# Storing each 1 MB weight slab of an eight-core hybrid layer as two halves of 1024 columns

**Profiler page.** How to read it: one execution, slowest core, us unless ns; L and a number is a source line. 1 busy time by engine, 2 the same in 40 slices (tenths; PEclk the granted TensorE clock), 3 DMA queues, 4 the chain that set the end, 5 groups by cost and what they waited for, 6 DMA issues and landing times.

```text
span 883.3 us, 15770 instructions; the slowest of 8 cores (861.0 to 883.3 us)
## 1 busy us (share of the span) xinstructions
PE 798.6 (90%) x5709; PEld 553.9 (63%) x5709; DVE 424.2 (48%) x972; ACT 258.5 (29%) x420; POOL 57.4 (6%) x64
## 2 busy tenths in 40 slices
PE   0779999888897999999999999999999996999785
PEld 0436666544575686776777787677777783777321
DVE  1233453546758587686334354344455656333101
ACT  4444332366766112112113222222322211111100
POOL 3000010022211000000000000000000013400000
PEclk9979999988999788888889999999999998799876
DMA  8999999899988798898999998999899999999995
GB/s 261 341 343 340 329 322 341 289 337 342 344 279 264 247 313 282 296 330 265 342 349 283 322 325 295 343 344 344 279 338 350 328 308 305 304 344 348 322 323 202
DMA packets 39211, 277.45 MB, mean 314 GB/s; under 512 B 4752, under 2 KB 5088, under 8 KB 5856
## 3 DMA queue, kind: packets, MB, share of 16 engines
q1 hardware_dynamic: 37728, 272.91, 92.0%
q0 software_dynamic: 1264, 3.53, 1.3%
q10 hardware_dynamic: 144, 0.02, 0.0%
HBM read 276.17 MB, written 0.26 MB: 313 GB/s over the span
## 4 chain that ended last, share of the span: by engine, by line
PE 74%; DMA 8%; DVE 7%; ACT 4%; issue 3%; DVEq 2%; ACTq 2%; POOL 1%; SPq 0%; POOLq 0%
PE bank L722 13%; PE bank L924 12%; PE bank L926 12%; PE bank L925 12%; DMA raw_late<-weights 3%; PE bank L907 3%; PE bank L709 3%; PE bank L908 3%; PE bank L909 3%; DMA xs<-tokens 2%; PE bank L757 2%; DMA raw<-weights 2%; PE bank L700 2%; PE bank L747 2%; PE bank L742 2%
## 5 line engine op out<-in xcount | busy, mean ns | idle before, releaser
L924 PE MATMUL bank<-h_hi,w_hi 128*128 128x512 f32 (+1 forms) x512 | 195.9, 383 | 0.4 <-DVE w_lo L1304 0.4
L925 PE MATMUL bank<-h_lo,w_hi 128*128 128x512 f32 (+1 forms) x512 | 192.6, 376 | 0.0
L926 PE MATMUL bank<-h_hi,w_lo 128*128 128x512 f32 (+1 forms) x512 | 192.6, 376 | 0.0
L1055 ACT ACTIVATE w_hi<-raw 128x1024 fp32r<-128x1024 f32 x72 | 76.1, 1057 | 249.3 <-PE bank L926 134.4
L1304 DVE TENSOR_TENSOR w_lo<-raw,w_hi 128x1024 fp32r<-128x1024 f32 x72 | 87.7, 1224 | 120.2 <-ACT w_hi L1055 119.7
L924 PEld LDWEIGHTS bank<-h_hi,w_hi 128*128 128x128 f32 x512 | 102.5, 200 | 14.3 <-issue 4.4
L926 PEld LDWEIGHTS bank<-h_hi,w_lo 128*128 128x128 f32 x512 | 101.7, 199 | 10.7
L925 PEld LDWEIGHTS bank<-h_lo,w_hi 128*128 128x128 f32 x512 | 101.9, 199 | 10.1
L722 PE MATMUL bank<-raw,h_own 128*32 128x512 f32 x600 | 74.5, 622 | 0.5 <-DMA raw<-weights 0.5
L709 PE MATMUL bank<-raw,small 128*32 128x256 f32 x512 | 35.2, 414 | 32.1 <-DMA raw<-weights 32.1
L907 PE MATMUL bank<-h_hi,w_hi 128*128 128x512 f32 x128 | 54.3, 424 | 0.0
(11 more groups left out here) (266 smaller groups left out, 1022.8 us busy)
## 6 DMA issues: line engine op xcount, KB each, us to landing
raw<-weights SPq DMA_DIRECT2D x213, 1024.0 KB, 13.6
b_state<-weights SPq DMA_DIRECT2D x23, 1024.0 KB, 12.4
raw_late<-weights SPq DMA_DIRECT2D x16, 1024.0 KB, 12.6
xs<-tokens SPq DMA_DIRECT2D x4, 1024.0 KB, 13.4
a_state<-weights SPq DMA_DIRECT2D x4, 1024.0 KB, 9.7
e_state<-rows POOLq DMA_DIRECT2D x5, 256.0 KB, 8.5
e_state<-level_masks_b POOLq DMA_DIRECT2D x1, 448.0 KB, 8.9
b_state<-decay_weights POOLq DMA_DIRECT2D x6, 64.0 KB, 10.5
```

The lines of the kernel that those rows point to most:

```text
L924: pe.matmul(dst, hi, h_hi[:, kt, first_slot:SLOTS], start=kt == 0, stop=False)
L925: pe.matmul(dst, hi, h_lo[:, kt, first_slot:SLOTS], start=False, stop=False)
L926: mm = pe.matmul(dst, lo, h_hi[:, kt, first_slot:SLOTS], start=False, stop=kt == KT - 1)
L1055: act.activation(w_hi[half][:, :], w[:, half * (UNIT // 2):(half + 1) * (UNIT // 2)], ACT.Copy).then_inc(hi_done, 1)
```

**Starting point.**

- measured, median of 3: 886.04 us (884.6 to 886.31)
- profiled execution: time, span of the slowest core: 884.82 us, 883.3 us
- spans of cores 0 to 3, of cores 4 to 7: 861.0 to 868.7 us, 881.4 to 883.3 us
- TensorE (PE) busy: 798.6 us, 90%
- VectorE, ScalarE, GpSimd busy: 48%, 29%, 6%
- DMA packets: 39211, 277.45 MB, mean 314 GB/s
- of these under 8 KB: 5856
- issue to landing of a slab in `raw`, median of 213: 13.6 us
- ScalarE's split (L1055) waiting for a slab: 89.0 us, 12 times
- matmuls of L709 waiting for a slab: 32.1 us, 5 times

**Task.**

```python
D_MODEL = 2048; SEQ = 256; CTX_LEN = 256
h_x = rms_norm(x, norm_g) * (1 + scale) + shift          # scale, shift, gate = silu(c) @ w_ada + b_ada
a_q, a_i, a_ff, a_fb, a_g, b_q, b_k, b_v, b_rf, b_rb, b_g, m_a, m_b = split(h_x @ w_in)
...                                                      # gated scans over latents and context
y = sigmoid(m_a) * (o_a @ w_pa) + sigmoid(m_b) * (o_b @ w_pb)
return rms_norm(x + gate * (y @ w_out), final_norm_g)
```

**Modification.** A slab's 1 MB stays one contiguous piece of memory, but holds first columns 0 to 1023 of all 128 partitions (rows of 4 KB, 4 KB apart), and after them, 512 KB on, columns 1024 to 2047. The DMA reads both rows of a partition into the same place as before. The buffers, the number of DMAs, their order, the semaphores and all the arithmetic are unchanged. The host stores the stream in the new order.

```diff
-    w_d = dram("weights", (len(STREAM), P, UNIT))
+    w_d = dram("weights", (len(STREAM), 2, P, UNIT // 2))
...
-                sp.dma_start(raw[slot][:, :], w_d[n]).then_inc(raw_here[slot], 16)
+                sp.dma_start(raw[slot][:, :].rearrange("p (h n) -> p h n", h=2), w_d[n].rearrange("h p n -> p h n")).then_inc(raw_here[slot], 16)
...
-            "weights": stream,
+            "weights": np.ascontiguousarray(stream.reshape(-1, P, 2, UNIT // 2).transpose(0, 2, 1, 3)),
```

**Forecast.** The weight stream and TensorE (busy throughout from 300 to 450 us) were taken to bound the kernel. Of 39 us for the added packets a tenth, +4 us, was taken on the late stretches and last wait, giving 890 us, range 873 to 918.

**Outcome.** About level: a run takes 0.34% more time than it did.

The changed kernel is slower by 0.34%: the ratio to the kernel before is 1.0034, 95% interval 1.0019 to 1.0048, which is 3.0 us (1.7 to 4.2) of 886 us. The profiled execution took 888.27 us, its slowest core (core 2) 886.7 us.

What follows compares the result with a forecast made beforehand.

Steps and rivals of the forecast that it cites:

- the sum: Whole DMA stream: 2048 added packets for each engine at about 19 ns, 39 us if all paid, a tenth taken, +4 us.
- The price of a packet: DMA queues 0 and 1: a straight line through their mean packet times leaves about 19 ns for a packet without bytes.
- The share that is paid: Late stretches and the last wait: a tenth of the 39 us for all added packets, +4 us.
- the fixed cost hides: Stretches of full DMA: packets spend part of their time waiting for memory, hiding a small fixed cost, so mostly unpaid.
- the late stretches: From 570 us on: weight stream bounds the kernel, engines busy 97 to 100% at 328 and 335 GB/s.
- The way to the other side: From 570 us to the end: rows 4 KB apart spread better, rate up 3%, 9 us off, 877 us; faster had 0.30.

**Why the prediction was right, and where a step of it failed.**

The direction and nearly the size were right: +4 us (890 us) was predicted, and 3.0 us (1.7 to 4.2) were measured. The prediction gave a slower kernel a chance of 0.50 and had a range of 45 us, so the agreement to 1 us says little by itself. The main cause is the one that the sum was made of: a packet costs its DMA engine a fixed time besides its bytes, and twice as many packets are read. An undisturbed 8 KB packet took 309 ns, a 4 KB packet 159 ns and, in a run with four packets for each 8 KB, a 2 KB packet 84 ns: 9 ns for each that are not bytes. Where throttled cores set the time, as in the first measurement, the loss falls in the drain, the last 37 slabs behind a gap of the stream that ends at about 753 us, where the engines have no pause up to the end. It took 120.2 us in the mean of three kernels with 8 KB packets in it and 122.5 us in the mean of five with 4 KB packets (the first profiles of before and after alone: 119.95 and 121.60 us). With the change made in those 37 slabs alone the kernel was 0.45% slower (0.06 to 0.84%), and 2.0 to 2.2 us slower where the slowest cores had the same clock.

Point by point:

- The price of a packet, 19 ns by a straight line through the means of two queues, was twice too high: 9 ns. The two means held unequal waits for memory: before, the 4 KB packets of the small queue had a mean 52 ns above their median, that is 104 ns for 8 KB, and the weight queue's 8 KB packets 77 ns. The medians hold none of it. All 2048 added packets of an engine are then 18 us and not 39 us.
- The share that is paid, a tenth, was a guess and too low: of the 18 us, 3.0 us or a sixth were paid, 1.7 to 2.7 us of them in the drain, which reads a seventh of the slabs. The two errors nearly cancelled. That is luck, and the step that failed is the reason given for the share.
- The prediction said that the fixed cost hides in the time that packets wait for memory, since the rate in stretches of full DMA moved between 295 and 335 GB/s. That was a misreading: the stretch with 295 GB/s had a DMA share of 0.89, and over the share the three rates are 331, 338 and 335 GB/s, nearly one rate. Nor does the cost hide there: for 8 KB the packets took 77 ns above their undisturbed time before, 75 ns after, and 83 ns with 2 KB packets, and the whole mean rose by 7.0 ns of the 9. What hides it is the engines' idle time. From 300 to 450 us the DMA share rose from 0.89 to 0.91 and from 570 to 730 us from 0.97 to 1.00, at the same GB/s, with TensorE at 150.00 of 150 us and 160.00 of 160 us in both kernels.
- The prediction took the late stretches from 570 us on as bound by the stream, since its engines were busy for 97%. TensorE was busy for all of the 160 us there. On the cores with a clock of 0.917 to 0.927, which set the time, the issue that opens the drain came at 752.2 us before and 752.4 us after in the mean (four cores each). Only the part behind it was bound by the stream.
- Where TensorE is less throttled, the body (the slabs ahead of the drain) pays too, which the prediction did not separate. In the first two profiles, cores at 0.954 to 0.963 had their opening issue at 736.7 us before and at 739.6 us after. On one later chip, cores over 0.948 had a median span of 864.8 us before, 867.85 us with the change in the first 219 slabs alone and 868.85 us with the whole change; cores at 0.915 to 0.925 had 882.75, 883.15 and 884.7 us.
- From chip to chip the loss differs by more than the clock explains. 4 KB packets in the old memory order cost 0.83% (0.45 to 1.22%) on one chip, 6.8 us where the slowest core had a clock over 0.94 and 7.2 us where it had less. On another the same kernel lost 0.25% (-0.16 to 0.66%), beside the change with 0.29% (-0.22 to 0.80%). On the chip with the higher loss the engines were idle for 24 us ahead of the drain with 8 KB packets, against 40 us in the first profile, and an 8 KB packet took 392 ns in the mean against 386 ns. Less idle time to hide in fits the higher loss, but why that chip has less is not shown.
- The way to the other side, that rows 4 KB apart are read faster than rows 8 KB apart, was given 9 us. Side by side on one chip, the mean packet took 197.9 ns with rows 4 KB apart and 198.2 ns with rows 8 KB apart. No gain of the order is seen, nor a loss.
- Not foreseen was that SyncE is held in its issues. With the change it stands in the chain at the end (3.42 and 6.22 us in single issues), since its queue then takes only some 7 slabs, an estimate from the 21.6 us between the last issue and its landing at 3.1 to 3.2 us a slab. It costs nothing that these runs show: with 8 KB packets and an artificial limit of 7 slabs under way the ratio was 1.0005 (0.9967 to 1.0043) and the drain 120.4 us.

The ratio alone does not settle the body's part of the loss on a throttled chip: with the change in the first 219 slabs alone the kernel measured +0.30% (-0.22 to 0.82%), an interval that holds both nothing and all of it. What lies below that ratio points to little: the drain took 120.3 us, the six throttled cores opened it at 752.1 us, as before, and the median span of such cores rose by 0.4 us, against 1.95 us with the whole change.

**What to carry to other kernels.**

Price a DMA's layout by undisturbed packets of the two sizes, not by mean times of queues, and multiply by the packets of the stretch in which the DMA engines have no pause up to the end. Ahead of the last gap of the stream, idle time can take up added packets: all of them on this kernel's throttled cores, only a part on the others. Divide a rate by its DMA share before two stretches are compared. A DMA share of 97% beside a TensorE at 100% is no proof that the stream is the limit: look when the first issue behind a gap comes. And the idle time that hides a cost depends on the clock that TensorE is granted and on the chip: one kernel with 4 KB packets lost 0.83% (0.45 to 1.22%) on one chip and 0.25% (-0.16 to 0.66%) on another.

**What the runs showed of the hardware.**

- A packet from memory to on-chip memory took 309, 159 and 84 ns (medians) for 8, 4 and 2 KB, which is 9 ns and 27.3 GB/s. The packets of 4 bytes took 9 ns in the mean. The Trainium skill's page "DMA: Bandwidth & Descriptors", "Specifications", puts the least transfer for line rate at 512 B. The trace is not at one rate above it: an engine moved 26.5 GB/s in undisturbed packets of 8 KB and 24.4 GB/s in those of 2 KB (309 and 336 ns for 8 KB). Packets of 2 KB made this kernel 4.07% slower, as 55 us of added engine time exceed the idle time.
- An issue of 128 packets took SyncE 328 ns and one of 256 packets 368 ns (medians). Single issues took up to 14.7 us with the change (5.1 us before), and with 512 packets half of them took over 2.6 us.
- What the mean packet took above the median came to 75 to 83 ns for 8 KB in all the traces, whatever the size and order of the packets.
